# Experts sorted by count, groups of four in five slot tiles, one of them shared by 32-row lanes

**Profiler page.** The page is one execution under the profiler, slowest core; times in us unless marked ns, Lnnn a source line. Parts: engine busy times, 40 slices in busy tenths (PEclk is TensorE's granted clock), DMA queues, the critical chain, the costliest instruction groups (busy, mean ns, idle before and its releaser), DMA issues.

```text
span 1172.9 us, 15021 instructions
## 1 busy us (share of the span) xinstructions
PE 1092.5 (93%) x4720; PEld 588.9 (50%) x4721; DVE 492.7 (42%) x1021; ACT 414.5 (35%) x770; POOL 134.2 (11%) x201
## 2 busy tenths in 40 slices
PE   8999999999999969999999899995789999999991
PEld 6646755444566624446455544443634444444440
DVE  3111343345764531441335223236503656565664
ACT  0101332445432225453332111112023565655653
POOL 4100000000000010000000000000012434333332
PEclk9999999999999979999999799997589999999996
DMA  8312342432310041115703732214175689887732
GB/s 255 94 37 85 132 144 72 147 118 87 92 52 21 3 86 45 34 48 10 207 15 91 261 124 96 72 63 159 51 256 195 222 292 388 288 294 267 295 105 79
DMA packets 120299, 157.91 MB, mean 135 GB/s; under 512 B 30618, under 2 KB 93402, under 8 KB 120218
## 3 DMA queue, kind: packets, MB, share of 16 engines
q1 hardware_dynamic: 92778, 103.98, 28.6%
q10 hardware_dynamic: 16416, 30.17, 7.1%
q0 software_dynamic: 11056, 23.10, 5.7%
HBM read 139.47 MB, written 52.73 MB: 164 GB/s over the span
## 4 chain that ended last, share of the span: by engine, by line
PE 68%; DMA 11%; DVE 7%; issue 6%; ACT 4%; SPq 1%; POOL 1%; ACTq 1%; POOLq 0%; DVEq 0%
PE psum_all L1465 19%; PE psum_all L1988 10%; PE psum_all L1581 7%; PE psum_all L1536 5%; DMA arena<-slot_rows,partner_now 4%; DMA arena<-x_scratch,tok_now 4%; PE psum_all L1612 3%; PE psum_all L1646 3%; PE psum_all L2080 3%; PE psum_all L1670 2%; PE psum_all L1789 1%; PE psum_all L1638 1%; PE psum_all L1609 1%; DVE arena L2804 1%; DVE arena L2781 1%
## 5 line engine op out<-in xcount | busy, mean ns | idle before, releaser
L1465 PE MATMUL psum_all<-arena 128*128 128x512 f32 (+7 forms) x800 | 231.4, 460 | 0.4 <-DMA arena<-in_w_in 0.4
L2080 PE MATMUL psum_all<-arena 128*128 x400 | 181.1, 607 | 2.7 <-issue 1.7
L1465 PEld LDWEIGHTS psum_all<-arena 128*128 128x128 f32 (+1 forms) x800 | 128.5, 179 | 89.7 <-issue 63.2
L2080 PEld LDWEIGHTS psum_all<-arena 128*128 128x128 f32 x400 | 75.9, 195 | 90.5 <-issue 90.3
L1988 PE MATMUL psum_all<-arena 128*128 128x512 f32 (+1 forms) x288 | 119.7, 598 | 0.0
L1121 ACT ACTIVATE psum_all<-psum_all,neg_max 128x128 f32<-128x128 f32 (+7 forms) x96 | 65.7, 684 | 104.9 <-DVE neg_max L2212 104.6
L1581 PE MATMUL psum_all<-arena 128*128 128x384 f32 (+1 forms) x288 | 92.5, 474 | 0.0
L2068 PE MATMUL psum_all<-arena 128*128 x200 | 90.3, 594 | 1.1 <-ACT arena L1410 1.1
L1988 PEld LDWEIGHTS psum_all<-arena 128*128 128x128 f32 (+1 forms) x288 | 50.7, 186 | 62.5 <-issue 62.4
L1581 PEld LDWEIGHTS psum_all<-arena 128*128 128x128 f32 x288 | 53.2, 190 | 35.9 <-issue 6.5
L2212 DVE TENSOR_REDUCE neg_max<-psum_all 128x1 f32<-128x128 f32 (+7 forms) x96 | 65.0, 719 | 1.6
(11 more groups left out here) (417 smaller groups left out, 1472.9 us busy)
## 6 DMA issues: line engine op xcount, KB each, us to landing
slot_rows<-slot_rows ACTq DMA_DIRECT2D x8, 2048.0 KB, 8.6
arena<-in_w_exp_gate SPq DMA_DIRECT2D x16, 1024.0 KB, 9.0
arena<-in_w_exp_up SPq DMA_DIRECT2D x16, 1024.0 KB, 11.7
arena<-in_w_exp_down SPq DMA_DIRECT2D x16, 1024.0 KB, 14.7
slot_rows<-arena ACTq DMA_DIRECT2D x24, 512.0 KB
arena<-in_x_prompt SPq DMA_DIRECT2D x16, 512.0 KB, 4.2
arena<-in_w_in SPq DMA_DIRECT2D x2, 2048.0 KB, 11.2
arena<-in_cache_nsa_kv SPq DMA_DIRECT2D x64, 64.0 KB, 1.8
```

Source lines behind the costliest of these rows:

```text
L1465: ins = nc.tensor.matmul(row_bank(j)[p0:p0 + n, 0:cn], xT[:, k, tok0(t):tok0(t) + n], wv[:, k, c0:c0 + cn], start=(k == 0), stop=(k == KD ...
L2080: ins = nc.tensor.matmul(psum[0][:], xT_slot[:, k, :], arena[:, bass.ds(w_at + k * 2 * F, 2 * F)], start=(k == 0), stop=(k == KD - 1))
```

**Starting point.**

| what | value |
|---|---|
| time, median of 3 | 1174.53 us (1173.57 to 1176.55) |
| profiled execution | 1175.32 us, span 1172.9 us |
| granted TensorE clock, mean | 0.955 |
| PE busy | 1092.5 us (93%) |
| gate and up matmuls (L2080) | 181.1 us busy, x400 |
| down matmuls (L2068) | 90.3 us busy, x200 |

**Reference program.**

```python
def moe(x, w_router, w_gate, w_up, w_down):
    shp = x.shape
    xt = x.reshape(-1, shp[-1])
    probs = jax.nn.softmax(jnp.matmul(xt, w_router, preferred_element_type=f32), axis=-1)
    grp_top, _ = lax.top_k(probs.reshape(-1, N_GROUPS, EXP_PER_GROUP), TOP_K)
    g_sel = jnp.argmax(grp_top.sum(-1), axis=-1)
    in_grp = (jnp.arange(N_EXPERTS) // EXP_PER_GROUP)[None, :] == g_sel[:, None]
    top_w, top_i = lax.top_k(jnp.where(in_grp, probs, -1.0), TOP_K)
    top_w = top_w / top_w.sum(-1, keepdims=True)
    gate = jnp.einsum('nk,nke->ne', top_w, jax.nn.one_hot(top_i, N_EXPERTS, dtype=f32))
    h = jax.nn.silu(jnp.einsum('nd,edf->nef', xt, w_gate)) * jnp.einsum('nd,edf->nef', xt, w_up)
    y = jnp.einsum('nef,efd->nd', h * gate.astype(h.dtype)[..., None], w_down)
    return y.reshape(shp)
```

**Modification.** The experts are sorted by their counts on VectorE. A group of four takes the g-th of each quarter of that order and has five fixed tiles: one each for four roles and, third of the five, a mixed one with four lanes of 32 rows: two of role 0, one of role 1, one of role 2. A role thus holds 192, 160, 160 or 128 rows; rows above that go to general tiles behind the 20 fixed ones. The 20th tile and the general ones run in a loop, the first 19 are unrolled. Gate and up, and down weights, have semaphores of their own, and no expert is loaded before the order is known.

```diff
+        N_EW = 4
+        NG = NE // N_EW
+        GROUP = N_EW + 1
+        STATIC = NG * GROUP
+        LANE = 32
+        MIXED = 2
+        LANES = [0, 0, 1, 2]
+        BASE = [0, 1, 3, 4]
...
+            def lanes_of(out, lhs, rhs, k, n_k):
+
+                for q, i in enumerate(LANES):
+                    rows = slice(q * LANE, (q + 1) * LANE)
+                    ins = nc.tensor.matmul(out[rows, :], lhs[:, rows], rhs(i), start=(k == 0), stop=(k == n_k - 1),
+                                           tile_position=(0, q * LANE), skip_group_check=True)
+                return ins
...
                 for k in range(KD):
-                    ins = nc.tensor.matmul(psum[0][:], xT_slot[:, k, :], arena[:, bass.ds(w_at + k * 2 * F, 2 * F)],
-                                           start=(k == 0), stop=(k == KD - 1))
+                    if isinstance(t, int) and t % GROUP == MIXED:
+                        ins = lanes_of(psum[0], xT_slot[:, k, :],
+                                       lambda i: gate_up_at(i)[:, k].rearrange("p c n -> p (c n)"), k, KD)
+                        continue
...
+                        if isinstance(t, int) and t % GROUP == MIXED:
+                            ins = lanes_of(psum[2 + half], h_T[:, f, :], lambda i: down_at(i)[:, f, cols], f, F // P)
+                            continue
...
-                if t == 2:
-                    sp.wait_ge(ys_ready, 1)
-                    sp.wait_ge(ew_in[1], EW_FIRST[1])
-                    sp.wait_ge(ew_in[2], EW_FIRST[2])
-                    load_expert(sp, 1, 1)
...
+            sp.wait_ge(experts_sorted, 1)
+            gate_up(0, 0)
             sp.wait_ge(slots_ready, 1)
             sp.wait_ge(xs_in, 16)
+            gate_up(0, 1)
+            down(0, 0)
             sp.wait_ge(indices_ready, 1)
...
+            gate_up(0, 2)
+            down(0, 1)
+            down(0, 2)
+            gate_up(0, 3)
+            down(0, 3)
...
+            link(V.scalar_tensor_tensor(out=key[:], in0=counts, scalar=float(NE), in1=iota_f[:, 0:NE], op0=ALU.mult,
+                                        op1=ALU.subtract))
+            link(V.tensor_tensor(le16_x[:], key[:].unsqueeze(1).to_broadcast([P, NE, NE]),
+                                 key[:].unsqueeze(2).to_broadcast([P, NE, NE]), ALU.is_gt))
+            link(V.tensor_reduce(rho[:], le16_x[:], AX.X, ALU.add))
...
+            order = le16_x[0:1]
+            link(V.tensor_tensor(order, rho[0:1, :].unsqueeze(1).to_broadcast([1, NE, NE]),
+                                 iota_f[0:1, 0:NE].unsqueeze(2).to_broadcast([1, NE, NE]), ALU.is_equal))
+            link(V.tensor_tensor(order, order, iota_f[0:1, 0:NE].unsqueeze(1).to_broadcast([1, NE, NE]), ALU.mult))
+            link(V.tensor_reduce(e_f[:, 0:NE], order, AX.X, ALU.add))
+            V.tensor_copy(table[:, 0:NE], e_f[:, 0:NE]).then_inc(experts_sorted, 1)
```

More of the change, by code:

```diff
@@ L356, in build @@
         s_stat = sb("s_stat", [P, 2, 4])
-        pages_loaded = sem("pages_loaded")
         nsa_cmp_in = sem("nsa_cmp_in")
@@ L442, in build @@
         rmax_ready = sem("rmax_ready")
-        rexp_ready = sem("rexp_ready")
         TOP_K = 2
-        MAX_SLOTS = (TOP_K * TOK + NE * (P - 1)) // P
-        MIN_SLOTS = -(-TOP_K * TOK // P)
+        N_EW = 4
[6 more added lines that the diff above has]
+        BASE = [0, 1, 3, 4]
+        CAPS = [P + LANE * LANES.count(i) for i in range(N_EW)]
+        TO_LANE = [P * (MIXED - BASE[i]) + LANE * LANES.index(i) - P if i in LANES else 0 for i in range(N_EW)]
+        STEPS = [[v[i] - v[i - 1] for i in range(1, N_EW)]
+                 for v in (TO_LANE, CAPS, [b - GROUP * NG * i for i, b in enumerate(BASE)], [a + c for a, c in zip(TO_LANE, CAPS)])]
+        MAX_GENERAL = TOP_K * TOK // (P + 1)
+        MIN_SLOTS, MAX_SLOTS = STATIC, STATIC + MAX_GENERAL
         NSL = MAX_SLOTS + 1
@@ L459, in build @@
         row_of = sb("row_of", [P, NSL], I32)
-        T_UPTO, T_LAST = NSL, NSL + NE
-        table = sb("table", [1, NSL + NE + 3], I32)
+        T_GENERAL, T_LAST = NE, NE + MAX_GENERAL
+        T_TRIPS = T_LAST + 3
+        table = sb("table", [1, T_TRIPS + 1], I32)
+        steps_of = sb("steps_of", [P, 4, N_EW - 1])
         free = [R_R1 + 3 * TILES + NE]
@@ L482, in build @@
         over = more(NE, TILES - 1)
-        n_tiles, upto, alt16 = more(NE), more(NE), more(NE)
+        n_over, upto, key, rho, tile0, room = [more(NE) for _ in range(6)]
+        above = more(NE, N_EW - 1)
+        by_role = more(4, NE, N_EW - 1)
+        place = more(4, NE)
+        late = more(TILES, NE)
         pos16 = more(TILES, NE)
@@ L493, in build @@
         gate2 = more(TOP_K, TILES)
-        e_cmp = more(NSL, NE - 1)[0:1]
-        e_f = more(NSL + NE + 3)[0:1]
+        e_cmp = more(MAX_GENERAL, NE - 1)[0:1]
+        e_f = more(T_TRIPS + 1)[0:1]
+        stored_by = at(R_X + 3 * D, NG * 2, GROUP).bitcast(I32)[0:1]
         partner_vals = ge_tile.rearrange("p c s -> p (c s)")[:, 0:TOP_K * TILES * NSL].rearrange("p (c s) -> p c s", s=NSL)
@@ L498, in build @@
         last_row = more(1)
-        N_EW = 4
         EW = KD * 2 * F + F // P * D
@@ L503, in build @@
         assert R_EW[1] == R_WO + KD * D and R_EW[2] <= R_UV
-        loads_of = [len(range(i, NE, N_EW)) for i in range(N_EW)]
         x_slot = at(R_X, D)
@@ L546, in build @@
         row_set = sem("row_set")
-        partner_cleared = sem("partner_cleared")
+        experts_sorted = sem("experts_sorted")
+        dn_in = [sem(f"dn_in{i}") for i in range(2)]
         xs_turned = sem("xs_turned")
@@ L640, in build @@
         CLEAR_AFTER = {G_QK * TILES + 4: 0, G_CQ * TILES: 1, G_CQ * TILES + 4: 2, G_CKV * TILES: 3, G_CKV * TILES + 4: 4,
-                       G_A * TILES: 5, G_A * TILES + 4: 6, N_ROWJ + 2: 7, N_ROWJ + 8: 8}
+                       G_A * TILES: 5, G_A * TILES + 4: 6, N_ROWJ + 2: 7, N_ROWJ + 8: 8, N_ROWJ + 12: 9}
         assert 4 * (len(CLEAR_AFTER) - 1) + 1 == NSL
@@ L737, in build, with expert_matrix, load_gate_up, gate_up_at @@
         act_step = sem("act_step")
[L739 to L747, removed]
+        def expert_matrix(w, e):
+            return w[0, bass.ds(e, 1)].rearrange("o a b -> (o a) b").rearrange("(k p) n -> p k n", p=P)
+        def load_gate_up(sp, gu, e, done):
+            sp.dma_start(gu[:, :, 0, :], expert_matrix(w_exp_gate, e)).then_inc(done, 16)
+            sp.dma_start(gu[:, :, 1, :], expert_matrix(w_exp_up, e)).then_inc(done, 16)
+        def gate_up_at(i):
+            return at(R_EW[i], KD, 2, F)
+        def down_at(i):
+            return at(R_EW[i] + KD * 2 * F, F // P, D)
         block = ctx.enter_context(nc.Block())
@@ L801, in _ @@
                 if g == G_CQ:
-                    sp.dma_start(pages[:], page_table.rearrange("(o b) n -> o (b n)", o=1)).then_inc(pages_loaded, 16)
-                    sp.wait_ge(pages_loaded, 16)
+                    sp.dma_start(pages[:], page_table.rearrange("(o b) n -> o (b n)", o=1)).then_inc(lf_past_in, 16)
+                    sp.wait_ge(lf_past_in, 16)
                     load_pages(cache_fox_logf[0].rearrange("n p h -> n p h"), lf_past, NB * NPG, 0, lf_past_in)
@@ L922, in _, with expert_at, gate_up @@
             sp.wait_ge(r_done, TILES)
-            load_expert(sp, 0, 0)
             for i, row in enumerate((ln_g, ln_b)):
                 sp.dma_start(ln_row[1][:, i, :], row[0, 1].partition_broadcast(P)).then_inc(ln_in, 16)
+            def expert_at(g, i):
+                return sp.value_load(table[0:1, i * NG + g:i * NG + g + 1], min_val=0, max_val=NE - 1)
+            def gate_up(g, i):
+                if g:
+                    sp.wait_ge(hid_done, GROUP * (g - 1) + (MIXED if i in LANES and BASE[i] < MIXED else BASE[i]) + 1)
+                load_gate_up(sp, gate_up_at(i), expert_at(g, i), ew_in[i])
@@ new lines, in down @@
+            def down(g, i):
+                n = N_EW * g + i
+                if n >= 2:
+                    sp.wait_ge(dn_in[n % 2], 16 * (n // 2))
+                if g:
+                    sp.wait_ge(down_done, GROUP * (g - 1) + (MIXED if i in LANES and BASE[i] < MIXED else BASE[i]) + 2)
+                sp.dma_start(down_at(i), expert_matrix(w_exp_down, expert_at(g, i))).then_inc(dn_in[n % 2], 16)
+            sp.wait_ge(ew_in[1], EW_FIRST[1])
+            sp.wait_ge(ew_in[2], EW_FIRST[2])
@@ L926, in _ @@
+            sp.wait_ge(experts_sorted, 1)
+            gate_up(0, 0)
             sp.wait_ge(slots_ready, 1)
             sp.wait_ge(xs_in, 16)
+            gate_up(0, 1)
+            down(0, 0)
             sp.wait_ge(indices_ready, 1)
[L929 to L946, removed]
+            gate_up(0, 2)
[3 more added lines that the diff above has]
+            down(0, 3)
+            for g in range(1, NG):
+                gate_up(g, 0)
+                gate_up(g, 1)
+                down(g, 0)
+                gate_up(g, 2)
+                down(g, 1)
+                down(g, 2)
+                if g < NG - 1:
```

(140 more changed lines are left out.)

**Outcome.** Change in run time: -2.5%.

The changed kernel takes 1145.24 us (median of 4, 1143.81 to 1147.94) against 1175.37 us in the same series: ratio 0.9748, 95% interval 0.9724 to 0.9772, 30 us less.

The account below looks back on a forecast made before the run. The prediction took TensorE to bound the expert stage from the second slot tile on. 57 us for five tiles, less 18 for mixed tiles and 3 for stalls, gave 36 us saved: 1138 us, range 1120 to 1160.

Parts of the forecast that it names:

- five tiles less: Expert stage: 20 fixed slot tiles replace 25, so five tiles, 57 us, leave the path.
- the lanes: Four mixed tiles: each costs between 0 and 6.5 us more, taken as 4.5, 18 us in all.
- stalls: Expert stage: 3 us added, after estimating that weight transfers want about 320 to 335 GB/s.
- TensorE bounds the stage: Expert stage from the second slot tile on: the next tile starts 11.39 us after it, with no idle time between.
- the counts fit 20 tiles: Slot table: expert counts were expected to stay within 192, 160, 160 or 128 by role, needing no general tiles.
- four different weights: Mixed tile: each of eight gate and up steps becomes four 32-column matmuls over 512 columns, each with its own weights.
- The 321 GB/s: Expert stage before the change: the transfer rate taken for it, with a DMA share of 0.89.
- The sort's 5 us: Before the slots: about a dozen small VectorE instructions, some 5 us, absorbed by the second tile's 12.57 us weight wait.
- The tail stays: End of the kernel, after the expert stage: no change in time was expected.

**Why the direction was right and three terms were wrong.**

The prediction was 1138 us, range 1120 to 1160: 57 us for five tiles less, minus 18 us for the lanes, minus 3 us for stalls. Measured were 1145.24 us against 1175.37 us, 30 us less. The main cause of the gain is the five tiles, 11.4 us each, that left a stage bound by TensorE; the main cause of what is missing of it is a new wait in GpSimd's order, 20 us.

- **TensorE bounds the stage, and the counts fit 20 tiles: right.** 25 tiles became 20, and no general tile ran. A pitch is the time from the start of one tile's gate and up to the next one's. Without the new wait 17 pitches took 196.3 us; at the 11.54 us of before they would take 196.2 us.
- **A mixed tile costs 4.5 us more, 18 us in all: wrong in size.** Without the new wait the pitches that hold a mixed tile's matmuls were 11.73 and 11.68 us instead of 11.40 us: some 0.6 us more for each mixed tile, 2.5 us over the stage. I priced a lane at twice the 0.088 us of a 256-column record of 32 columns, and read that mean as the price at full clock. It is the mean of 32 records that took 1.93 us at a granted clock of 1.00 (2.4 GHz) and 32 that took 3.64 us at 0.50 (1.2 GHz). At the full clock such a record takes 0.060 us, and the same sum (96 times twice that, less 10.3 us) gives an estimate of 1.3 us for a mixed tile. In the mixed tiles a lane's record of 512 columns took 0.112 us, about a quarter of a full record's 0.43 us. I also counted four different weights; two of the four lanes share those of one expert. With all lanes put on one column group the kernel took 1260.49 us, so that they lie side by side is what makes them cheap.
- **Stalls of 3 us, and from the transfers: wrong, and this step hid the most.** I counted bytes, not the order in which GpSimd asks for rows. Two experts of one token can meet in a mixed tile, so the gather of its partner rows has to wait for that tile's own store (32.5 us in four waits). The next tiles' token rows are asked for by the same engine behind it, and TensorE, the bound, waited 15.5 us for them in all (before: 2.2 us), and ran some matmuls behind the waits at the lower clock (0.52 granted behind one of them). With the gathers turned to data that nobody writes and the wait kept, the kernel took 1147.50 us; with that wait alone taken away 1127.35 us. With half of the weight bytes from the second group on, and the wait kept, it took 1133.69 us: crowded transfers made the late rows later, but with prompt requests 369 GB/s held up nothing. The 321 GB/s that I took for the stage of before was one stretch of 50 us; from 900 to 1131 us its mean was 273 GB/s.
- **The sort's 5 us are absorbed by the second tile's wait for weights: wrong.** From the ranks to the first of the slot matrices VectorE took 833.28 - 824.17 = 9.1 us instead of 827.08 - 822.93 = 4.2 us, which is the 5 us forecast; the ranks themselves came 1.2 us later. The first tile began 6.9 us later, the second 5.7 us later (868.89 against 863.22) and the third 4.5 us. The 12.57 us in the chain of before are how long a transfer of weights took, not how long TensorE waited. Its idle time there was 1.41 us, as its timeline of before shows, so little more than that could be absorbed. Another 1.2 us came back in that tile's own gate and up, 8.62 us instead of 9.93, some 3 us of it instead of some 5.6 us at a granted clock of 0.50.

```profile
863.22 9.93 PE L2080 MATMUL psum_all<-arena 128*128 x16 [1.41 <-issue]
```

- **The tail stays: off by 2.5 us**, 43.98 us from the last tile's first matmul to the end, before 41.48 us. No run here tests why.

From the third tile to the last, the 37.2 us less are 57.0 us for five pitches of 11.40 us and 3.1 us of small pauses of before, less 2.5 us for the lanes and 20.4 us for the wait. So the lanes were priced some 16 us too dear and the stalls some 17 us too cheap, and the two nearly cancelled; the sort and the tail, 7.0 us less the 3.1 us of pauses, are most of the 6 us by which the gain fell short of the forecast. The range held by that luck, not by the terms.

**What to carry to other kernels.**

When work of different owners is put into one tile, look for the consumers that relied on tiles being separate: here one gather had to wait for its own tile's store, 32.5 us in four waits, and the kernel lost 20 us. A queue that is worked in order passes such a wait on to everything behind it, so GpSimd, busy 10% of the span, held up TensorE, which is the bound; follow what stands behind a new wait before counting bytes. A price read from a row is good only at the clock at which the row ran: here one mean mixed records of 0.060 and 0.114 us. The four small matmuls on separate column groups came out at about a quarter of a full one each (0.112 against 0.43 us); putting them on one group is the check.

**What was not expected of the hardware.**

Four 32-column f32 matmuls, each with its own pass over 512 moving columns (two of the four with the same weights), took hardly longer than one full matmul: 7.07 us for 64 records against 7.03 us for 16. With all four on one column group the 64 records took 27.65 us, 3.9 times as long. The Trainium skill, "TensorE: Matmul & The Clock Gate", section "Measured speedup vs the span model", has a speedup of 2.38 for three 32-column tiles over 512 columns. That is 0.79 for each tile, the four here gave 0.98 each, and the measurement decides for this kernel.

A wait of TensorE cost more than its length. Four stretches of the changed kernel: the 2.49 us in which it waited for a tile's token rows, the turn of these rows behind it, the down matmuls, and a part of these by itself. Columns: stretch, its length, then the busy time of TensorE's matmuls, its weight loads, VectorE, ScalarE and GpSimd, each with the number of instructions, then the granted clock, the DMA share and GB/s.

```profile
924.00:926.50 2.50, 0.03 (x1) 0.00 (x0) 2.44 (x5) 1.22 (x3) 1.51 (x2) 1.00 1.03 384
926.50:928.30 1.80, 1.78 (x9) 1.79 (x10) 0.09 (x1) 1.78 (x3) 0.00 (x0) 0.52 1.10 349
928.30:932.50 4.20, 4.20 (x9) 1.67 (x9) 2.06 (x4) 3.86 (x7) 0.87 (x2) 0.80 1.05 366
...
930.00:931.00 1.00, 1.00 (x4) 0.52 (x3) 0.61 (x1) 0.99 (x3) 0.18 (x1) 1.00 1.05 406
```

The clock was 0.52, near the 1.2 GHz level, when TensorE went on after an idle 2.49 us, and was back at 2.4 GHz (1.00) from 930 us on. The turn took 1.96 us instead of 1.04 to 1.09, and the down matmuls 4.45 us instead of 3.60. After another wait of 2.00 us, at 1070.77, turn and down took their usual 1.09 and 3.60 us.
